# Router logits taken from the residual, rows normalised per token, and the second expert's rows gathered from a list

### What is the reference?

```python
x = x + gate1 * (merged @ w_out)
h2 = rmsnorm(x, norm2_g) * (1.0 + scale2) + shift2        # x / sqrt(mean(x*x) + eps) * g
# hierarchical_moe(h2, ...)
g_prob = softmax(h2 @ rg_w + rg_b)                        # 4 groups, the best one is taken
e_logits = (h2 @ re_w + re_b).reshape(T, 4, 4)            # 4 experts in each group
e_prob = softmax(e_logits of the chosen group)            # the best two, renormalised
for e in range(16):
    act = silu(h2 @ w_gate[e]) * (h2 @ w_up[e])           # 1024 -> 512
    out += combine[:, e] * (act @ w_down[e])              # 512 -> 1024
x = x + gate2 * out
return rmsnorm(x, final_g)
```

### Which lines change?

The logits are taken from the residual `x` with router weights that GpSimd has multiplied by `g * (1 + scale2)` ahead; the token's norm and a bias row (`shift2 @ rw + b`, made early by small matmuls) are applied to the 512 x 20 logits. The token rows are turned from `x` times `g * (1 + scale2)`, which ScalarE writes behind each tile of `w2_out`; the norm and the shift are applied on the way out of PSUM, rows 0 and 1 by VectorE, rows 2 and 3 by ScalarE and GpSimd. Unit 0 is still picked by matmuls; for unit 1 a matmul makes a list of tokens (`second_list`), and GpSimd gathers the rows from `hs` by it, ahead of the table of places. `turn` of unit 0 moves behind `w_gate` of unit 1, `prep(2)` moves into `down(0)`, and the computation of the combination weights (`weights`) moves from unit 0 to the end of unit 15. The diff, cut:

```diff
@@ tensor
+        b = take("shift_logits", (7,))
...
+        for k in range(8):
+            last = pe.matmul(b[0:32, 0:1], RW[:, 32 * k:32 * k + 32], modt[:, 24 + k:25 + k], start=(k == 0), stop=(k == 7))
...
-        row_sums(("rms", 5), RST)
-        spread(("rmsb", 5), 3)
-        b = take("logits")
+        def token_rows(i, hf, bank):
+            b = take(("hr", i, hf), (bank,))
+            pe.wait_ge(*A(("xg", 4 * hf + 3)))
+            transposes(b, [(b[:, 128 * k:128 * k + 128], M[:, 4 * hf + k, 128 * i:128 * i + 128]) for k in range(4)],
+                       ("hr", i, hf))
+        b = take("logits", (7,))
+        pe.wait_ge(*G("rwg"))
         for k in range(8):
-            pe.wait_ge(*A(("ht", k)))
-            last = pe.matmul(b[32 * (k % 4):32 * (k % 4) + 32, :], RW[:, 32 * k:32 * k + 32], M[:, k, :], start=(k < 4),
+            pe.wait_ge(*V(("ev", ("w2_out", k))))
+            last = pe.matmul(b[32 * (k % 4):32 * (k % 4) + 32, :], RW[:, 32 * k:32 * k + 32], X[:, k, :], start=(k < 4),
                              stop=(k >= 4), skip_group_check=True)
+        row_sums(("rms", 5), RST, (4,))
+        for i in range(3):
+            token_rows(i, 0, i)
+        b = take("logits_t", (5,))
...
+        token_rows(3, 0, 3)
+        for i, bank in enumerate((6, 7, 2, 3)):
+            token_rows(i, 1, bank)
...
+        def second_list():
+            b = take("list", (7,))
+            pe.wait_ge(*V(("pick", 1)))
+            for i in range(4):
+                last = pe.matmul(b[:, 0:1], PICK[1][i], RG["tk"][:, i:i + 1], start=(i == 0), stop=(i == 3))
+            last.then_inc(*P.up("list"))
...
+                if u == 0:
+                    pe.wait_ge(*V(("row", 1, hf)))
+                    pe.wait_ge(*G(("row", 3, hf)))
...
-                    if u > 1:
-                        last = pe.transpose(b[:, 128 * k:128 * k + 128], XIN[u % 2][:, c:c + 128], identf[:, :])
+                    if u:
+                        rows_ = XIN1 if u == 1 else XIN[u % 2]
+                        last = pe.transpose(b[:, 128 * k:128 * k + 128], rows_[:, c:c + 128], identf[:, :])
                         continue
+                    if hf == 0 and k == 3:
+                        second_list()
...
+                if c == 2 and u == 0:
+                    prep(2)
                 if c == 2 and following:
                     turn(u + 1)
...
                 up(u, "w_gate", 2)
+                if u == u0 + 1:
+                    turn(u0)
                 if u != 1 and u < u1 - 1:
                     prep(u + 1)
                 up(u, "w_up", 3)
-                if u == 1:
-                    prep(2)
                 if u > u0:
                     down(u - 1, True)
-                else:
-                    turn(u)
@@ scalar
+            act.activation(M[:, m, :], X[:, m, :], ACT.Copy, scale=gsc[:, 8 + m:9 + m]).then_inc(*A.up(("xg", m)))
...
+        evict("logits", TMP[:, 0, :])
         root(("rms", 5), 0)
-        for k in range(8):
-            act.wait_ge(*V(("htw", k)))
-            act.activation(M[:, k, :], M[:, k, :], ACT.Identity, bias=modt[:, 24 + k:25 + k]).then_inc(*A.up(("ht", k)))
-        evict("logits", TMP[:, 0, :], ACT.Identity, bias=vecs[:, V_BF + 1:V_BF + 2])
...
+        for hf in range(2):
+            for i in (2, 3):
+                evict(("hr", i, hf), HROWS[i][:, 512 * hf:512 * hf + 512], scale=NR[:, i:i + 1], also=[("rowa", i, hf)])
+        for i in (2, 3, 0, 1):
+            act.wait_ge(*(G if i > 1 else V)(("row", i, 1)))
             act.dma_start(t["hs"][128 * i:128 * i + 128, :], HROWS[i]).then_inc(*HST.up("all"))
@@ vector
-        diagonal(("rmsb", 5), 0, 3)
-        for k in range(8):
...
-            dve.scalar_tensor_tensor(M[:, k, :], X[:, k, :], gsc[:, 8 + k:9 + k], ps["rmsb", 5], ALU.mult,
-                                     ALU.mult).then_inc(*V.up(("htw", k), ("ev", ("rmsb", 5))))
+        token_rows(0)
         dve.wait_ge(*P("logits_t"))
-        dve.tensor_copy(LG, ps["logits_t"][:, 0:80]).then_inc(*V.up(("ev", "logits_t")))
+        for i in range(4):
+            dve.scalar_tensor_tensor(LG[:, 20 * i:20 * i + 20], ps["logits_t"][:, 20 * i:20 * i + 20], NR[:, i:i + 1], RBW,
+                                     ALU.mult, ALU.add).then_inc(*V.up(("ev", "logits_t")))
...
             rts(PICK[0][i], IO, RG["r0"][:, i:i + 1], None, ALU.is_equal, keys=(("pick", 0),))
+        token_rows(1)
+        rts(RG["no1"], RG["no1"], 1e6, -1e6, ALU.mult, ALU.add)
+        rtt(RG["r1"], ps["rank"][:, 1:64:16], RG["no1"], ALU.add)
+        for i in range(4):
+            rts(PICK[1][i], IO, RG["r1"][:, i:i + 1], None, ALU.is_equal, keys=(("pick", 1),))
...
+        dve.wait_ge(*P("list"))
+        rcopy(SLOT1[:, :], ps["list"][:, 0:1], "list", ("ev", "list"))
...
             tiles("w_down", u1 - 1)
+            if u0 == 0:
+                weights()
             finish_rows(u1 - 1)
@@ gpsimd
+        pool.wait_ge(*G("sh"))
+        for hf in range(2):
+            h = slice(512 * hf, 512 * hf + 512)
+            for i in (2, 3):
+                pool.wait_ge(*A(("rowa", i, hf)))
+                tt(HROWS[i][:, h], HROWS[i][:, h], SH[:, h], ALU.add, ("row", i, hf))
+        pool.wait_ge(*V("list"))
+        pool.wait_ge(*V(("row", 1, 1)))
+        pool.wait_ge(*G(("row", 3, 1)))
+        pool.wait_ge(*HST("all"))
+        pool.indirect_dma_start(XIN1, None, t["hs"], bass.IndirectOffsetOnAxis(ap=SLOT1[:, 0:1], axis=0)).then_inc(*XS[1].up(1))
         pool.wait_ge(*LD["src"](0))
         pool.wait_ge(*NONE("all"))
         pool.wait_ge(*V("pos"))
...
-        pool.wait_ge(*HST("all"))
...
-            pool.wait_ge(*P(("xt", max(u - 2, 1), 1)))
+            pool.wait_ge(*P(("xt", 0 if u == 3 else u - 2, 1)))
```

More of the change, by code:

```diff
@@ L205, in build_program @@
     EXI = sb("EXI", [1, 8], I32)
+    SLOT1 = sb("SLOT1", [128, 1], U32)
     ps = Psum([ctx.enter_context(nc.psum_tensor(f"ps{i}", [128, 512], F32))[:, :] for i in range(8)])
@@ L218, in build_program @@
         "vecs", "onesf", "identf", "rotT", "tab", "sltm", "maskb", "maskz", "maskt", "pe2", "mcb", "cw2",
-        "ctb", "wp", "ict", "mod", "modt", "adab", "nf", "fb0", "fb1", "fb2", "fb3", "rw", "rk", "io", "src", "none", "g2r", "g2b", "gfb")}
+        "ctb", "wp", "ict", "mod", "modt", "adab", "nf", "fb0", "fb1", "fb2", "fb3", "rw", "rk", "io", "src", "none", "g2r", "g2b", "gfb", "shr", "shb")}
     NONE = mark("slot_table_cleared", 16)
@@ L344, in build_program @@
     G2, GF, G2B = flat(TAB[:, :, :]), flat(VV[:, :, :]), flat(TMP[:, 2:4, :])
+    SH, SHB = flat(VV[:, :, :]), flat(PC[:, 0:2, :])
+    RD, RBW = KCZ[0:32, 3, 0:32], PE2[:, 0:20]
     LG = RT[:, 560:640]
@@ L347, in build_program @@
     PICK = [[TMP[:, j, 128 * i:128 * i + 128] for i in range(4)] for j in (0, 3)]
+    XIN1 = flat(VV[:, :, :])
     HROWS = [PB[:, 0, 0:1024], PB[:, 1, 0:1024], TB[:, 0, 0:1024], TB[:, 1, 0:1024]]
@@ L740, in tensor @@
         row_sums(("rms", 4), SQ2, RB)
+        b = take("shift_logits", (7,))
+        pe.wait_ge(*LD["rw"](0))
+        pe.wait_ge(*V(("ev", "modt")))
+        for k in range(8):
+            last = pe.matmul(b[0:32, 0:1], RW[:, 32 * k:32 * k + 32], modt[:, 24 + k:25 + k], start=(k == 0), stop=(k == 7))
+        last.then_inc(*P.up("shift_logits"))
         spread(("rmsb", 4), 3, RB)
@@ L850, in tensor @@
             dense("w2_sb", m // 2, RA, 4, 4, (lambda k: V(("ev", ("po", 4 + k)))) if m == 0 else None, RB)
-        dense_two([("w2_out", 0), ("w2_out", 1)], RH, lambda k: V(("mg2", k)) if k % 2 == 0 else G(("mg2", k)))
+        b = take("bias_rows", (7,))
+        pe.wait_ge(*V("rd"))
+        pe.matmul(b[:, 0:32], onesf[0:32, :], RD, start=True, stop=True).then_inc(*P.up("bias_rows"))
+        dense_two([("w2_out", 0), ("w2_out", 1)], RH, lambda k: V(("mg2", k)) if k % 2 == 0 else G(("mg2", k)), RB)
         for m in range(2, 8):
-            dense("w2_out", m, RH, 0, 8)
-        pe.wait_ge(*V(("sq5", 7)))
-        row_sums(("rms", 5), RST)
-        spread(("rmsb", 5), 3)
-        b = take("logits")
-        pe.wait_ge(*LD["rw"](0))
+            dense("w2_out", m, RH, 0, 8, None, RB)
+        def token_rows(i, hf, bank):
[5 more added lines that the diff above has]
+        pe.wait_ge(*G("rwg"))
         for k in range(8):
-            pe.wait_ge(*A(("ht", k)))
-            last = pe.matmul(b[32 * (k % 4):32 * (k % 4) + 32, :], RW[:, 32 * k:32 * k + 32], M[:, k, :], start=(k < 4),
+            pe.wait_ge(*V(("ev", ("w2_out", k))))
+            last = pe.matmul(b[32 * (k % 4):32 * (k % 4) + 32, :], RW[:, 32 * k:32 * k + 32], X[:, k, :], start=(k < 4),
                              stop=(k >= 4), skip_group_check=True)
         last.then_inc(*P.up("logits"))
-        b = take("logits_t")
+        pe.wait_ge(*V(("sq5", 7)))
+        row_sums(("rms", 5), RST, (4,))
+        for i in range(3):
+            token_rows(i, 0, i)
+        b = take("logits_t", (5,))
         pe.wait_ge(*LD["rk"](0))
@@ L871, in tensor @@
```

(146 more changed lines are left out.)

### Where does the old version spend its time?

One profiled execution on the slowest core, in us unless ns is written; L12 is line 12 of the kernel. 1 busy time (PEld: TensorE's weight loads), 2 busy tenths in 40 slices (PEclk: granted clock), 3 DMA queues, 4 the chain that ended last, 5 costly groups with the idle time before them and its releaser, 6 DMA issues.

```text
span 1604.4 us, 19649 instructions
## 1 busy us (share of the span) xinstructions
PE 1533.8 (96%) x7371; PEld 1207.1 (75%) x7371; DVE 895.6 (56%) x1450; ACT 747.4 (47%) x1187; POOL 720.1 (45%) x444
## 2 busy tenths in 40 slices
PE   7998999999999999999998999999999799999993
PEld 6675656888887888888886777777888588888872
DVE  5348986144143673947436222441012689999994
ACT  5226886223243323232334533632223478888872
POOL 4255656444674645555462744734465222111001
PEclk9999999999999999999998999999999899999996
DMA  6320000422233465554220421212326489999944
GB/s 248 128 96 27 1 1 20 146 92 92 95 109 138 175 223 181 189 201 174 94 93 27 152 99 57 76 53 82 102 86 249 169 290 398 390 379 371 380 171 171
DMA packets 74364, 249.65 MB, mean 156 GB/s; under 512 B 11686, under 2 KB 13030, under 8 KB 74264
## 3 DMA queue, kind: packets, MB, share of 16 engines
q1 hardware_dynamic: 66976, 234.41, 40.7%
q0 software_dynamic: 4608, 7.51, 1.3%
q10 hardware_dynamic: 2680, 6.42, 1.1%
HBM read 243.90 MB, written 12.66 MB: 160 GB/s over the span
## 4 chain that ended last, share of the span: by engine, by line
PE 86%; DVE 6%; issue 2%; ACT 2%; POOL 2%; DMA 1%; SPq 0%; DVEq 0%; ACTq 0%; POOLq 0%
PE ps L419 16%; PE ps L423 16%; PE ps L420 16%; PE ps L924 4%; PE ps L920 4%; PE ps L921 4%; PE ps L441 2%; PE ps L947 2%; PE ps L951 2%; PE ps L442 2%; PE ps L445 2%; PE ps L948 2%; PE ps L632 1%; POOL RS L294 1%; PE ps L598 1%
## 5 line engine op out<-in xcount | busy, mean ns | idle before, releaser
L294 POOL TENSOR_TENSOR RS<-RAW,RS 128x1024 fp32r<-128x1024 f32 x174 | 434.5, 2499 | 430.9 <-ACT RS L289 430.6
L289 ACT ACTIVATE RS<-RAW 128x1024 fp32r<-128x1024 f32 x306 | 321.2, 1056 | 238.3 <-PE ps L423 147.4
L419 PE MATMUL ps<-RH,RS 128*128 128x512 f32 x816 | 323.5, 396 | 11.1 <-ACT RS L289 8.4
L423 PE MATMUL ps<-RH,RS 128*128 128x512 f32 x816 | 319.2, 391 | 1.2 <-POOL RS L294 1.2
L420 PE MATMUL ps<-RH,RS 128*128 128x512 f32 x816 | 318.6, 390 | 0.0
L419 PEld LDWEIGHTS ps<-RH,RS 128*128 128x128 f32 x816 | 153.9, 189 | 45.7 <-ACT RS L289 10.1
L423 PEld LDWEIGHTS ps<-RH,RS 128*128 128x128 f32 x816 | 153.7, 188 | 35.1 <-POOL RS L294 2.0
L420 PEld LDWEIGHTS ps<-RH,RS 128*128 128x128 f32 x816 | 154.0, 189 | 32.7 <-issue 1.4
L294 DVE TENSOR_TENSOR RS<-RAW,RS 128x1024 fp32r<-128x1024 f32 x132 | 154.7, 1220 | 10.6 <-ACT RS L289 10.1
L419 PE MATMUL ps<-RA,RS 128*128 128x512 f32 x400 | 157.2, 393 | 0.0
L423 PE MATMUL ps<-RA,RS 128*128 128x512 f32 x400 | 156.3, 391 | 0.0
(11 more groups left out here) (354 smaller groups left out, 2665.7 us busy)
## 6 DMA issues: line engine op xcount, KB each, us to landing
RAW<-in_w_ff SPq DMA_DIRECT2D x64, 512.0 KB, 4.5
RAW<-in_w_gate SPq DMA_DIRECT2D x46, 512.0 KB, 7.2
RAW<-in_w_up SPq DMA_DIRECT2D x45, 512.0 KB, 6.9
RAW<-in_w_down SPq DMA_DIRECT2D x39, 512.0 KB, 6.3
PB<-in_ada SPq DMA_DIRECT2D x24, 512.0 KB, 3.7
TB<-in_ada SPq DMA_DIRECT2D x24, 512.0 KB, 3.7
M<-in_w_down SPq DMA_DIRECT2D x17, 512.0 KB, 6.9
RAW<-in_w_gb SPq DMA_DIRECT2D x16, 512.0 KB, 3.3
```

What stands on the lines that cost most here:

```text
L289: act.activation(RS[:, spl[n], 0, :], raws[slot[n]], ACT.Copy).then_inc(*HI.up(n))
L294: eng.tensor_tensor(RS[:, s, 1, :], raws[slot[n]], hif(RS[:, s, 0, :]), ALU.subtract).then_inc(*mark.up(n))
L419: pe.matmul(b[:, :], wh, xh, start=(k == 0), stop=False)
L423: last = pe.matmul(b[:, :], wl, xh, start=False, stop=(k == K - 1))
```

### How fast was the old version?

| | |
|---|---|
| time, median of 3 runs | 1605.0 us (1604.01 to 1605.47) |
| profiled execution, its own time | 1606.53 us |
| its span in the trace | 1604.4 us |
| TensorE busy | 1533.8 us, 96% |
| VectorE, ScalarE, GpSimd busy | 895.6, 747.4, 720.1 us |
| share of TensorE in the chain that ended last | 86% |
| granted TensorE clock, 1200.0 to 1243.5 us / 1243.5 to 1276.0 us / 1300 to 1340 us | 1.00 / 0.79 / 1.00 |
| share of DMA in the same stretches | 0.59 / 0.41 / 0.96 |

### What happened to the run time?

Run time stayed within half a per cent, down by 0.42%.

The changed kernel takes 1597.8 us (median of 5 runs, 1594.71 to 1601.38) against 1605.0 us (5 runs, 1603.35 to 1605.89): a ratio of 0.9958, with a 95% interval of 0.9943 to 0.9973. It is faster by 7.2 us, about half of what was forecast. The profiled execution is the slowest of the five, 1601.38 us with a span of 1599.6 us, 4.8 us under the span of before; so amounts read from this trace may lie somewhat above those of a median run.

The account below looks back on a forecast made before the run. TensorE was taken to bound the experts, and a dependent chain the stretch from w2_out to them. Terms 6.5 + 6.3 + 1.8 - 1 gave about 13.5 us, so 1591.5 us, between 1584 and 1600 us.

Parts of the forecast that it names:

- The logits leave the chain some 6.5 us earlier: Between w2_out and the experts: logits at 1253.5 us, routing unchanged in length, experts starting near 1269.5 us, about 6.5 us earlier.
- Unit 1's 7.14 us of matmuls become eight transposes: At unit 1's rows on TensorE: eight transposes, 0.87 us in later units, replace the matmuls, saving 6.3 us.
- The wait at unit 0's turn is hidden: At the start of the experts: TensorE's 1.80 us wait at unit 0's turn disappears behind unit 1's gate.
- The combination weights fit into VectorE's idle time in the last unit: In the last unit: VectorE has idle time for the combination weights; no time was added to the sum.
- One us of waiting for gathered rows: At unit 1's gather: rows land near 1275 us, just when unit 0's gate ends, so 1 us of waiting is allowed.
- the slow side: GpSimd's queue makes unit 1's rows some 7 us and unit 2's 10 us late, ending at 1609 us; slower: chance 0.07.
- The weights might fall behind: In the experts: weight tiles fall behind while gathered rows come late, part of the case ending at 1609 us.

### Why was the prediction wrong?

The main cause of the measured outcome: the change makes the experts start earlier and takes unit 1's matmuls away, which is worth 13 us, and gives back 9 us of it (in the traced run, the slowest of five) in one place, where TensorE waits 6.1 us for the rows of unit 2, gathered by the table of places, and then runs about 3 us longer at the lower clock. With the wait left out the kernel took 1590.8 us; with the table computed and written ahead of unit 1's list it took 1590.1 us; the changed kernel takes 1597.8 us, the kernel before 1604.4 to 1605.0 us.

- *The logits leave the chain some 6.5 us earlier, routing keeps its length with the rows' norm and shift beside it, and the experts start 6.5 us earlier.* The total is nearly right, by luck in part. The logits were ready 9.95 us earlier (at 1249.91 us, where 1253.5 us was forecast), but routing up to the first picks took 9.44 us instead of 5.94 us: four of VectorE's operations took 3.1 us longer while GpSimd added the shift to the rows. The two misses cancel. The first picks came 6.45 us earlier and the experts' first matmul 5.31 us (1270.63 against 1275.94 us), as the list's eight small matmuls, 0.79 us, now stand among those that pick unit 0's rows; `w2_out` ended 0.7 us later in this run.
- *Unit 1's 7.14 us of matmuls become eight transposes.* Right: 1.06 us. The gather by the list came in time, again by two misses that cancel: it was to be issued near 1267 us and to land 7.5 us later; it was issued at 1270.97 us and landed 5.4 us later, at about 1276.4 us, and TensorE turned the rows at 1276.48 us.
- *The wait at unit 0's turn is hidden.* Right: no wait is left there, 1.80 us before.
- *The combination weights fit into VectorE's idle time in the last unit.* Right: they end at 1564.4 us, and VectorE then waits 2.89 us more for TensorE.
- *One us of waiting for gathered rows, taken off a gain of 14.6 us.* This step failed. The prediction priced the gather of unit 1 alone and allowed 1 us. It named a late unit 2 only as the way to the slow side, and did not set down when the table's rows would arrive beside when TensorE would ask for them. The spare time was there to be read: in the kernel before, the table's read is issued at 1288.77 us and its first gather at 1291.66 us; this landed 7.2 us later, and TensorE turned unit 2's rows at 1307.62 us, with 8.8 us to spare. In the changed kernel TensorE asks for them at 1297.1 us, 10.5 us sooner, and they land at 1303.1 us, 4.3 us later: 8.8 - 10.5 - 4.3 makes 6.0 us too late, and the wait was 6.1 us. With the lower clock behind it the term was 9.2 us in the trace, not 1.
- *Two things made the term, and it took both: with either taken away the wait was 0.3 us or none.* The list, its picks and two sets of token rows stand ahead of the table on VectorE and GpSimd, so that the read is issued at 1289.43 us, no earlier than before; with the table ahead it came 4.9 us sooner, counted from the sums of squares, and the wait fell to 0.3 us. And the weights, which start earlier too, load beside it: the table's 23 KB took 5.6 us to land, and 1.9 us with the weight loads held, where TensorE did not wait at all.
- *The weights might fall behind.* They did not: with the wait left out, the kernel was 13.6 us faster than the kernel before (1604.4 to 1590.8 us), and no wait for weights came up.

### What carries over to other kernels?

When a start is moved forward, list every consumer behind it with the time at which it will now ask, and the time at which its data can come; the first consumer may be served while the second, on a longer path, has just lost its slack. A shortcut for the first consumer that is queued ahead of the long path delays the long path: put the operations of the longest chain first on each engine, and the shortcut into the gaps. And undo each part of a change by itself: here the part that saved 6 us in its own place cost about 4 us net by the medians.

### What did the runs show of the hardware?

A small read depends on what else is loading: the 23 KB of the table landed in 1.9 us with the weight loads held and in 5.6 us beside them, at a DMA share of 0.98 from 1276 to 1300 us. The Trainium skill, on the page DMA: Bandwidth & Descriptors, in the section Issuing engines are not separate DMA queues, says that transfers started by different engines run on the same 16 DMA engines and interleave; the traces agree, since the weights come from SyncE's queue and the table's read from GpSimd's, and the read takes 5.6 us beside the weights and 1.9 us without them.

One wait of TensorE cost half as much again as its length: behind 6.1 us without work the eight transposes took 1.94 us instead of 0.87, at a granted clock of 0.50 from 1303.25 to 1308.60 us, and with a wait of 0.3 us they took 1.07 us.

The loads of the weights had more room than a DMA share of 0.98 suggests: held until unit 2's rows had landed (a DMA share of 0.68 from 1276 to 1300 us), they did not make TensorE wait for them later, and the share went up to 1.03 in the next 40 us.

VectorE's small operations with two inputs were long beside GpSimd's adds: four of 16 or 64 columns took 0.41 to 1.23 us within the 4.95 us of the adds, and 0.17 to 0.23 us in the kernel before, while a reduction among them took 0.17 us in both. The five kernels with the change all show it; none moves the adds, so the cause is not shown.
